# A fused hybrid decoder layer: other PSUM banks, buffers and order in the mixer stage, and later DRAM copies

## What was changed

- In the first nine blocks the squares of a norm are written to `mix_in` and wait for the mean of the block two before (`a_ms`); from block 9 on they go to `xb` and wait for the transpose, as before.
- Before slot 0, DVE and ScalarE do the same operations in another order; four of the eight scalings of W_o go behind block 8.
- The first part of the projections takes PSUM bank 7 in place of 2. In slots 29 to 31 W_o's output goes around banks 7, 1 and 2.
- On DVE, the product that makes z goes behind the third part (in the last slots, to the slot after); the third window difference goes to the slot after, ahead of attention.
- For block 32, the value rows for attention and those for the output have separate operations and semaphores.
- The prefills of y_prompt are issued later: prefill 2 behind the load of block 13, prefills 3 to 8 behind the loads of blocks 17, 19, 21, 24, 27 and 30.
- The copies of the requests' cached rows from DRAM to DRAM (`k_sample`, `v_sample`, `pool_sample`, `conv_sample`) are issued behind the row loads of the FFN's first group of four, not ahead of them.

```diff
--- before.py
+++ after.py
@@ -153,6 +153,7 @@
         s.g_ev = sem("g_ev")
         s.g_mm = sem("g_mm")
         s.v_sb = sem("v_sb")
+        s.kv_rows = sem("kv_rows")
         s.v_mm = sem("v_mm")
         s.k_halo = sem("k_halo")
         s.d_bias = sem("d_bias")
@@ -202,6 +203,7 @@
         s.z_mm = sem("z_mm")
         s.z0 = sem("z0")
         s.d_x = [sem("d_x0"), sem("d_x1"), sem("d_x2"), sem("d_x3")]
+        s.a_ms = sem("a_ms")
         s.a_sq = sem("a_sq")
         s.u_halo = sem("u_halo")
         s.scores = sem("scores")
@@ -220,7 +222,6 @@
         s.u0_zero = sem("u0_zero")
         s.q0_zero = sem("q0_zero")
         s.k0f = sem("k0f")
-        s.a_ms = sem("a_ms")
         s.a_rstd = sem("a_rstd")
         s.d_gpre = sem("d_gpre")
         s.den = sem("den")
@@ -434,7 +435,7 @@
 QKB = (3, 4)
 RING = (1, 2, 7)
 WOB = (1, 2)
-PARTB = (2, PTB, 7)
+PARTB = (7, PTB, 7)
 
 
 def super_of(B):
@@ -444,6 +445,17 @@
 def chunk_no(s, name):
 
     return 9 * (s - 1) + (FIRST_CHUNKS if s == 1 else CHUNKS).index(name)
+
+
+def wo_bank(p, half):
+    if p < 29:
+        return WOB[half]
+    return (PTB, PVB)[half] if p == NSLOT - 1 else (7, 1, 2)[(2 * (p - 29) + half) % 3]
+
+
+def late(p):
+
+    return p >= 29
 
 
 def v_column(B):
@@ -525,7 +537,7 @@
             st.ring[("v", B)] = bk
             claim(bk, s.v_sb, B)
         else:
-            bk, before = ring_bank(st, ("v", B), s.v_sb, B) if bk is None else take_bank(st, ("v", B), bk, s.v_sb, B)
+            bk, before = ring_bank(st, ("v", B), s.v_sb, B) if bk is None else take_bank(st, ("v", B), bk, *((s.kv_rows, 2) if B == 32 else (s.v_sb, B)))
             wait_bank(before)
         c0, c1 = (512, 768) if B == 32 else (640, 768)
         v0 = v_column(B)
@@ -612,7 +624,7 @@
             pe.wait_ge(s.mixT, p + 1)
         if p == 0 and half == 0:
             pe.wait_ge(s.wo_ready, 8)
-        bk, before = take_bank(st, ("wo", p, half), (WOB if p < NSLOT - 1 else (PTB, PVB))[half], s.z, 2 * p + half + 1)
+        bk, before = take_bank(st, ("wo", p, half), wo_bank(p, half), s.z, 2 * p + half + 1)
         wait_bank(before)
         for c in range(8):
             ins = pe.matmul(out=bank(t, bk), lhsT=t.mixT[:, c, :], rhs=t.W_o[:, c, half * 512:(half + 1) * 512],
@@ -769,9 +781,13 @@
 def mix_act(act, d, t, s, st):
     def a_sq(a):
         act.wait_ge(s.d_x[a % 4], 16 * (a // 4 + 1 + (a % 4 == 0) + (a == 33)))
-        if a >= 2:
+        if 2 <= a < 9:
+            act.wait_ge(s.a_ms, a - 1)
+        elif a >= 9:
             act.wait_ge(s.a_tr, a - 1)
-        act.activation(out=t.xb[a % 2][:], in_=t.x[a % 4][:], func=AF.Square, accum_out=t.ssq[a % 2][:, 0:1]).then_inc(s.a_sq, 1)
+
+        out = t.mix_in[a % 2][:] if a < 9 else t.xb[a % 2][:]
+        act.activation(out=out, in_=t.x[a % 4][:], func=AF.Square, accum_out=t.ssq[a % 2][:, 0:1]).then_inc(s.a_sq, 1)
 
     def evacuate(sn, name):
         n = chunk_no(sn, name)
@@ -887,19 +903,21 @@
             gs = slice(64 * g, 64 * g + 64)
             act.activation(out=t.q0z[gs, 4 * g + i, :], in_=ps[gs, 0:16], func=AF.Identity, bias=t.fm[gs, i:i + 1],
                            scale=1.0).then_inc(s.q0z, 1)
-    for name in ("k", "q0", "q1"):
-        evacuate(1, name)
+    evacuate(1, "k")
+    evacuate(1, "q0")
     a_sq(5)
-    for name in ("q2", "q3", "u3"):
-        evacuate(1, name)
+    evacuate(1, "q1")
+    evacuate(1, "q2")
     a_sq(6)
+    evacuate(1, "q3")
+    evacuate(1, "u3")
     exps(0, 0, (0, 1))
+    a_sq(7)
     evacuate(1, "u2")
-    a_sq(7)
     exps(0, 1, (0, 1))
-    sink_exp(0)
     evacuate(1, "u1")
     a_sq(8)
+    sink_exp(0)
     evacuate(1, "u0")
     a_sq(9)
     for p in range(NSLOT):
@@ -972,12 +990,14 @@
         ps = bank(t, st.ring[("v", B)])[:, v_column(B):]
         if B > 12:
             dve.wait_ge(s.pv, POS[B - 11] + 1)
-        if B == 32:
-            step(dve.tensor_tensor(out=t.kv_out[:, 128:256], in0=ps[:, 128:256], in1=t.b_v[:], op=ALU.add))
-            step(dve.tensor_tensor(out=t.kv_out[:, 0:128], in0=ps[:, 0:128], in1=t.b_k[:], op=ALU.add))
-            dve.tensor_copy(out=t.v[B % 12][:], in_=t.kv_out[:, 128:256]).then_inc(s.v_sb, 1)
-        else:
-            dve.tensor_tensor(out=t.v[B % 12][:], in0=ps[:, 0:128], in1=t.b_v[:], op=ALU.add).then_inc(s.v_sb, 1)
+        c0 = 128 if B == 32 else 0
+        dve.tensor_tensor(out=t.v[B % 12][:], in0=ps[:, c0:c0 + 128], in1=t.b_v[:], op=ALU.add).then_inc(s.v_sb, 1)
+
+    def kv_rows():
+
+        ps = bank(t, st.ring[("v", 32)])
+        dve.tensor_tensor(out=t.kv_out[:, 128:256], in0=ps[:, 128:256], in1=t.b_v[:], op=ALU.add).then_inc(s.kv_rows, 1)
+        dve.tensor_tensor(out=t.kv_out[:, 0:128], in0=ps[:, 0:128], in1=t.b_k[:], op=ALU.add).then_inc(s.kv_rows, 1)
 
     def score(p, half, j):
 
@@ -1157,9 +1177,9 @@
     a_evac(1)
     scale_win(6)
     scale_win(7)
-    a_mean(2)
     dve.wait_ge(s.row_tr, 2)
     dve.tensor_copy(out=t.cwb[:].rearrange("p c i -> p i c"), in_=bank(t, PTB)[:, 0:176].rearrange("p (i c) -> p i c", i=4)).then_inc(s.cw_sb, 1)
+    a_mean(2)
 
     step(dve.tensor_reduce(out=t.meta_rows[:], in_=t.ident_f[:, 112:128], axis=AX.X, op=ALU.add))
     a_scale(2)
@@ -1183,18 +1203,30 @@
     dve.tensor_tensor(out=t.W_pool[:].rearrange("p g e -> p (g e)"), in0=t.wp_in[:], in1=t.ps_bc[:], op=ALU.mult).then_inc(s.wpool, 1)
     dve.wait_ge(s.wpool, 1)
     dve.wait_ge(s.fm, 3)
-    for a in range(5, 9):
-        a_mean(a)
-        scale_wo(2 * a - 10)
-        a_scale(a)
-        scale_wo(2 * a - 9)
-        if a == 8:
-            for B in range(1, 5):
-                v_evac(B)
-        a_evac(a)
-        if a < 7:
-            for j in range(2):
-                score(0, a - 5, j)
+    a_mean(5)
+    a_scale(5)
+    scale_wo(0)
+    a_evac(5)
+    a_mean(6)
+    a_scale(6)
+    for j in range(2):
+        score(0, 0, j)
+    scale_wo(1)
+    scale_wo(2)
+    a_evac(6)
+    a_mean(7)
+    a_scale(7)
+    for j in range(2):
+        score(0, 1, j)
+    scale_wo(3)
+    a_evac(7)
+    a_mean(8)
+    a_scale(8)
+    for B in range(1, 5):
+        v_evac(B)
+    a_evac(8)
+    for c in range(4, 8):
+        scale_wo(c)
     a_mean(9)
     diff(1, 0)
     for p in range(NSLOT):
@@ -1214,6 +1246,8 @@
             mixT(p - 1)
         if p + 1 < NSLOT:
             score(p + 1, 0, 1)
+        if p > 1 and late(p - 1):
+            z_out(p - 2)
         if norm_of_slot(p) is not None:
             a_scale(norm_of_slot(p))
         recip(p)
@@ -1221,9 +1255,13 @@
             diff(1, 1)
             diff(1, 2)
         if bi == 0:
+            if p > 0:
+                diff(super_of(B), 2)
             diff(super_of(B), 3)
         attn(p)
         sample(p)
+        if p == 29:
+            kv_rows()
         if p + 1 < NSLOT:
             score(p + 1, 1, 0)
             score(p + 1, 1, 1)
@@ -1238,15 +1276,14 @@
             g_mean(p - 1)
         if norm_of_slot(p) is not None:
             a_evac(norm_of_slot(p))
+        part(2)
+        if p > 0 and not late(p):
+            z_out(p - 1)
         if norm_after_slot(p) is not None:
             a_mean(norm_after_slot(p))
-        if p > 0:
-            z_out(p - 1)
-        if sn is not None and bi == 3:
-            diff(sn, 2)
-        part(2)
     last = NSLOT - 1
     mixT(last)
+    z_out(last - 1)
     g_mean(last)
     z_out(last)
 
@@ -1420,7 +1457,7 @@
         if p == POS[30]:
             pool.wait_ge(s.pp_sb, 1)
             pool.dma_start(out=d.pool_prompt, in_=t.pp_sb[0:15, :]).then_inc(s.out_p, 16)
-            pool.wait_ge(s.v_sb, 32)
+            pool.wait_ge(s.kv_rows, 2)
             pool.dma_start(out=d.k_prompt, in_=t.kv_out[:, 0:128]).then_inc(s.out_p, 16)
             pool.dma_start(out=d.v_prompt, in_=t.kv_out[:, 128:256]).then_inc(s.out_p, 16)
             st.out_p += 3
@@ -1502,18 +1539,16 @@
     sp.dma_start(out=d.k_sample[:, 127, :], in_=t.z0[0:NS, 0:128]).then_inc(s.d_new, 16)
     sp.dma_start(out=d.v_sample[:, 127, :], in_=t.z0[0:NS, 128:256]).then_inc(s.d_new, 16)
     sp.dma_start(out=d.pool_sample[:, 14, :], in_=t.z0[0:NS, 256:768]).then_inc(s.d_new, 16)
+    load_x(13)
     prefill(2)
-    load_x(13)
-    load_x(14)
-    prefill(3)
-    for a in range(15, 33):
+    for a in range(14, 33):
         if a == 21:
             sp.wait_ge(s.s_out, 2)
             for h in range(8):
                 sp.dma_start(out=t.attn0[0:NS, h * 64:(h + 1) * 64], in_=t.o_hb[h * 16:(h + 1) * 16, :]).then_inc(s.d_attns, 16)
         load_x(a)
-        if a % 4 == 0 and a // 4 <= 8:
-            prefill(a // 4) if a // 4 > 3 else None
+        if a in (17, 19, 21, 24, 27, 30):
+            prefill((17, 19, 21, 24, 27, 30).index(a) + 3)
 
     sp.wait_ge(s.pool_mm, POS[0] + 1)
     sp.dma_start(out=t.g_pre_ffn_bc[:], in_=d.g_pre_ffn.partition_broadcast(128)).then_inc(s.d_gpre, 16)
@@ -1948,13 +1983,14 @@
     sp.wait_ge(s.d_z[0], z_dmas(NSLOT - 1))
     sp.wait_ge(s.d_z[1], z_dmas(NSLOT - 2))
```

(13 more changed lines are left out.)

## What the kernel has to compute

```python
h = rms_norm(x, g_pre_mix)
q, k, v, u = mixer_projection(h, w_in, b_in)            # 1024 -> 8 x 64 | 2 x 64 | 2 x 64 | 512
attn = window_attention_prompt(q, k, v, sinks, slopes)  # each token reads itself and the 128 before it
pool = multiscale_pool(u, 0, w_pool, pool_scale)        # trailing means over 2, 4, 8, 16, minus the token
mix = concat([rms_norm(attn, g_attn_out), rms_norm(pool, g_pool_out)]) @ w_o
x = x + rms_norm(mix, g_post_mix)
up = rms_norm(x, g_pre_ffn) @ w_up                      # 1024 -> 5632
c = conv_b + sum(up_ext[:, i:i + L] * conv_w[i] for i in range(3))
a = gelu(c[..., :2816]) * c[..., 2816:]
x = x + rms_norm(a @ w_down, g_post_ffn)
# also returned: the last 128 keys and values, 15 rows of u and 2 rows of up, of prompts and of requests;
# those of a request are its cached rows moved up by one, and the new row
```

## The kernel as it stood

| | |
|---|---|
| time, median of 3 runs | 1530.38 us (1528.97 to 1532.96) |
| the profiled execution, its own time | 1531.41 us |
| its span, slowest core (core 3) | 1530.4 us |
| spans of the 8 cores | 1516.5 to 1530.4 us |
| TensorE (PE) busy | 1396.9 us, 91% |
| VectorE (DVE) busy | 988.3 us, 65% |
| ScalarE (ACT) busy | 796.5 us, 52% |
| GpSimd (POOL) busy | 528.6 us, 35% |
| DMA | 123.40 MB, mean 81 GB/s |
| chain that ended last | PE 76%, DVE 6%, issue 6%, POOL 4%, DMA 3%, ACT 3% |

### One profiled run, no edit

One profiled execution on the slowest core, in us unless ns is written; L12 is line 12 of the kernel. 1 busy time (PEld: TensorE's weight loads), 2 busy tenths in 40 slices (PEclk: granted clock), 3 DMA queues, 4 the chain that ended last, 5 costly groups with the idle time before them and its releaser, 6 DMA issues.

```text
span 1530.4 us, 27937 instructions; the slowest of 8 cores (1516.5 to 1530.4 us)
## 1 busy us (share of the span) xinstructions
PE 1396.9 (91%) x8546; PEld 706.2 (46%) x8546; DVE 988.3 (65%) x1934; ACT 796.5 (52%) x1795; POOL 528.6 (35%) x619
## 2 busy tenths in 40 slices
PE   2686989898889669989999999999999999999997
PEld 2343555454545334444444444444445445444453
DVE  3565686677778647836846746746756756755871
ACT  1555676677778546625634634634634634634531
POOL 1334243354554434323322322323322322332321
PEclk9888899999999889999999999999999999999999
DMA  8599252567955469941031031031031031022004
GB/s 239 185 213 209 66 125 43 153 121 138 166 109 74 68 94 168 182 104 28 1 83 28 1 83 28 1 83 24 5 81 22 9 74 27 11 57 36 15 5 66
DMA packets 46498, 123.40 MB, mean 81 GB/s; under 512 B 13601, under 2 KB 23039, under 8 KB 46032
## 3 DMA queue, kind: packets, MB, share of 16 engines
q0 software_dynamic: 21584, 53.84, 23.9%
q1 hardware_dynamic: 24548, 67.68, 16.1%
q10 hardware_dynamic: 220, 0.09, 0.0%
HBM read 104.99 MB, written 54.24 MB: 104 GB/s over the span
## 4 chain that ended last, share of the span: by engine, by line
PE 76%; DVE 6%; issue 6%; POOL 4%; DMA 3%; ACT 3%; DVEq 0%; SPq 0%; POOLq 0%; ACTq 0%
PE ps L1591 40%; PE ps L1608 19%; PE ps L518 5%; PE ps L618 5%; DMA y_prompt<-z 2%; POOL win L1320 1%; ACT P L804 1%; DVE z L1056 1%; POOL win_tmp L1320 1%; PE ps L567 1%; POOL stat L1267 1%; DVE attn_sb L1013 1%; DMA x<-xp 1%; DVE mx L991 1%; PE ps L1577 1%
## 5 line engine op out<-in xcount | busy, mean ns | idle before, releaser
L1772 DVE SCALAR_TENSOR_TENSOR cc<-ps,cwb,cc 128x510 f32<-128x510 f32 x704 | 482.5, 743 | 162.8 <-ACT cc L1684 160.7
L1591 PE MATMUL ps<-xT,W_up 128*128 128x512 bf16 x2176 | 472.4, 379 | 1.2 <-DVE x1nT_m L1761 0.7
L1684 ACT ACTIVATE cc<-ps,cwb 128x510 f32<-128x510 f32 x352 | 274.2, 779 | 300.8 <-PE ps L1591 294.9
L1896 POOL TENSOR_TENSOR a_sb<-cc,cc 128x510 bf16<-128x510 f32 x176 | 225.8, 1283 | 432.9 <-ACT cc L1691 432.9
L1591 PEld LDWEIGHTS ps<-xT,W_up 128*128 128x128 bf16 x2176 | 212.6, 98 | 258.0 <-issue 2.2
L1608 PE MATMUL ps<-W_dn,a_sb 128*128 128x512 bf16 (+1 forms) x1408 | 308.6, 379 | 0.0
L1608 PEld LDWEIGHTS ps<-W_dn,a_sb 128*128 128x128 bf16 (+1 forms) x1408 | 149.7, 107 | 146.4 <-issue 1.3
L804 ACT ACTIVATE P<-ps,nm 128x256 bf16<-128x256 f32 (+2 forms) x264 | 121.1, 476 | 98.1 <-DVE nm L995 98.0
L1267 POOL TENSOR_TENSOR stat<-stat,mhalf 128x1 f32<-128x1 f32 (+1 forms) x103 | 66.6, 646 | 274.3 <-DVE stat L415 273.8
L518 PE MATMUL ps<-xT,W_in 128*128 128x512 bf16 x576 | 141.9, 392 | 14.9 <-DVE z L1056 13.8
L618 PE MATMUL ps<-W_o,mixT 128*128 128x512 bf16 x528 | 135.4, 403 | 21.8 <-DVE mixT L1043 21.7
(11 more groups left out here) (205 smaller groups left out, 1482.9 us busy)
## 6 DMA issues: line engine op xcount, KB each, us to landing
y_prompt<-z POOLq DMA_DIRECT2D x56, 512.0 KB, 5.7
x<-xp SPq DMA_DIRECT2D x32, 512.0 KB, 7.4
x_in<-y_prompt SPq DMA_DIRECT2D x28, 512.0 KB, 3.9
W_up<-w_up POOLq DMA_DIRECT2D x16, 384.0 KB, 7.1
W_dn<-w_down POOLq DMA_DIRECT2D x2, 2816.0 KB, 67.6
W_up<-w_in SPq DMA_DIRECT2D x8, 640.0 KB, 6.3
W_up<-w_o SPq DMA_DIRECT2D x8, 512.0 KB, 7.1
y_prompt<-z POOLq DMA_DIRECT2D x8, 504.0 KB, 5.5
```

What stands on the lines that cost most here:

```text
L1591: ins = pe.matmul(out=bank(t, bk), lhsT=up_weights(t, hv, j, c), rhs=t.x1nT[:, c, :], start=(c == 0), stop=(c == 7))
L1684: act.activation(out=t.cc[k % 2][hv][:, 0:WOUT], in_=bank(t, GV[k % 2][hv])[:, 2:512], func=AF.Identity, bias=t.cwb[:, ch, 3:4], scale=t.c ...
L1772: dve.scalar_tensor_tensor(out=c, in0=bank(t, GV[k % 2][hv])[:, i:i + WOUT], scalar=t.cwb[:, hv * NJ + j, i:i + 1], in1=c, op0=ALU.mult, o ...
L1896: pool.tensor_tensor(out=t.a_sb[:, j, 0:WOUT], in0=c[0][:, 0:WOUT], in1=c[1][:, 0:WOUT], op=ALU.mult).then_inc(s.a_mul, 1)
```

## Expected

The prediction took TensorE to be busy throughout the conv-FFN, so any gain lay in its mixer waits. Its terms were 6 + 8 + 8 + 3 = 25 us, less about 3, giving 1508 us, range 1492 to 1526.

## Measured

New time over old: 0.9912, so faster.

The changed kernel takes 1518.01 us, median of 4 runs (1514.53 to 1519.61), beside 1531.67 us for the kernel before: ratio 0.9912, interval 0.9889 to 0.9935, so 13.5 us less (interval 10.0 to 17.0). Ratios of all runs are of undisturbed executions, to the kernel before on the same chip.

What follows compares the result with a forecast made beforehand.

Steps and rivals of the forecast that it cites:

- that step: Mixer, transpose waiting for ScalarE's KT copy behind the first store into y_prompt: later third prefill saves 8 of 12.6 us.
- The opening: Mixer's opening blocks, seven transposes waiting 20.7 us for DVE's scaled rows: squares in another buffer and later W_o scalings save 6 us.
- The shared bank: Mixer projections waiting 13.8 us for z, whose bank they share: moving their first part to bank 7 saves 8 us.
- differences ahead of attention: Mixer, two window differences now ahead of attention: they cost about 3 us, taken off the sum of gains.
- the rival that the prediction named as its strongest: Mixer slots, DVE the limit: later z and differences delay work, waits only change names; about 1536 us; slower given 0.06.
- The last slots: Mixer's last four slots, W_o waiting for mixT (21.7 us in all): other banks and an earlier z save 3 us.
- The moved DRAM copies: Queue time freed under the W_dn load; TensorE loses only 4 us from 650 to 727 us, so counted 0.

## Afterwards

### Why the prediction was right in direction and too large

The forecast was 1508 us, 22 us less than before, with a range of 1492 to 1526 us; measured were 1518.0 us, 13.5 us less (ratio 0.9912, 0.9889 to 0.9935).

**The main cause.** The third and the fourth of eight copies of x into y_prompt no longer run beside the first store of the mixer. Before, the third was issued at 104 us on the slowest core, and the 512 KB store issued at 115 us landed 32.4 us later; ScalarE waited for that store, TensorE for ScalarE, and the way from slot 2 to slot 3 (a slot is one block's turn in the mixer) took 28.2 us on that core and 13.6 to 24.5 us on the others. With only these copies issued later it took 13.6 or 13.7 us on every core, and the kernel 0.9954 of the time before (0.9932 to 0.9975), 7.0 us less, about half of the whole gain. In the changed kernel the same store, with the second copy still beside it, lands 13.7 us after its issue; the next one, with no copy beside it, takes 5.9 us. So the store is slowed by copies that another engine issues: it comes from GpSimd, they come from SyncE. The Trainium skill, "DMA: Bandwidth & Descriptors", section "Issuing engines are not separate DMA queues", says that DMAs run on the same 16 engines and interleave, whichever engine issued them; the 32.4 and 13.7 us agree. The forecast named the third copy alone. The fourth was issued at 133 us, when the store had been under way for 18 us; what each of the two costs was not separated.

**The size of that step.** The forecast was 8 of the 12.6 us of TensorE's wait. In its place the step was larger: all of the wait went, 7.2 us on the median core, and on the core that had waited longest slot 2 to 3 became 14.7 us shorter. What the forecast left out is that the copies must run somewhere. With only the copies moved, the median core was 6.3 us ahead at slot 11 and 1.3 us at slot 20. That 7.0 us measured lie near the 8 of the forecast is therefore in part luck: a larger gain and a loss that was not counted. Copies 5 and 6 were issued 5 us apart, because SyncE first waits for the requests' attention and then issues a row of loads at once; on three cores TensorE stopped 4 to 7 us in the middle of a group of transposes that waits for nothing, and on four it stopped 2 to 4 us in a later group, with only copy 8 under way. With copies 5 to 8 back in their old places the stops were gone on all eight cores, and the FFN began at 558.9 us on the median core, not at 561.5. So the place of the copies makes the stops, but not simply that two of them meet. What the engine lacked in a stop the profile doesn't show; that it is an instruction that arrives late behind the copies fits, and is only argued. Whether the copies in these places make the slowest core faster stays open.

**The opening was the step that failed.** Forecast were 6 us from squares that no longer wait. The early blocks did come forward, block 7 by about 4 us, but block 8 by 1.4 us on average, since its norm hangs on GpSimd behind the pool's window sums that start no earlier than before (72.5 to 72.9 us, beside 71.6 to 73.3). Four scalings of W_o (2.7 us together) then stand ahead of slot 0 on DVE. Slot 0 came some 1.4 us later than before (98.2 to 98.6 us in four executions with the new opening, 96.2 to 97.6 in four with the old one), and with the opening put back the kernel took 0.9907 of the time before (0.9871 to 0.9943), no difference from the whole change that the times show. The forecast did name the window sums, but counted TensorE's waits in the opening and did not follow the chain to the engine that sets its end.

**The shared bank was counted too high.** Forecast were 8 us of 13.8, less 3 for differences ahead of attention (the forecast speaks of two; one of them stood there before): 5 us. The waits for z, the output of W_o, did vanish, 12.1 us on one core in the steady slots, but 9.3 us of them came back as waits for the next output of DVE, mixT; over eight cores the medians are 12.8 and 10.7 us. Net, with this part put back, the steady slots took 2.5 us longer, and the kernel 3.2 us, which is not clear of the noise (0.9933, 0.9904 to 0.9962, beside 0.9912). That was the rival that the prediction named as its strongest, waits that only change their names; it came true for about four fifths of the wait, and did not make the kernel slower.

**The last slots were counted too low.** Forecast were 3 us; put back alone, they cost 5.2 us (0.9946 to 0.9912, with intervals that just overlap), and the way from slot 28 to the FFN 4.0 us. The forecast called z earlier there; in VectorE's order its product comes later in these slots, behind mixT and not ahead of it. The wait for mixT was 13.2 us without and 7.5 us with the new banks and order, medians of eight cores. There are no projections and no norms any more in these slots, so that what is freed is not eaten up by DVE as it is in the steady ones fits, and is argued; banks and order were not tried apart.

**The moved DRAM copies** were counted as nothing, and in the time no gain is seen. With them put back into the shortened kernel it took 0.9881 of the time before (0.9859 to 0.9903), 4.7 us less than the whole change with intervals that overlap, although TensorE then waited up to 3.1 us for the W_down weights on four of eight cores.

Put together by runs on single parts, against the kernel before: 7.0 (copies of x) + 5.2 (last slots) + 3.2 (steady slots) - 0.8 (opening) - 4.7 (DRAM copies) = 9.9 us beside 13.5 measured, or 14.6 without the last term; the parts are known to some 3 to 7 us each, so the sum says no more than that nothing large is missing.

### What to carry to other kernels

Where an engine's waits are many, take off only what its releaser can give: a wait freed on an engine that is fed by another busy one can come back under the name of that engine's next output; here about a fifth of it was left as gain. A wait for a DMA that stands behind bulk copies went away whole once the copies left; but look up where the copies land, for they can cost time there too. Follow the chain to the last engine before counting on an earlier start, and compare such a start over several executions: here it moved by up to 6 us on one core while nothing ahead of it was changed.

### What the runs showed of the hardware

Two things were not expected. First, while copies of x into y_prompt (2 MB each, DRAM to DRAM) ran, TensorE stopped in the middle of a group, with no semaphore between its instructions: in one case 3 of 16 transposes were done, and the other 13 came 7.1 us later. In all profiled executions together there are 34 stops of more than 1.5 us that wait for nothing the profile shows, up to the FFN, none of them in the kernel before. Of these, 31 end within 0.8 us of the landing of a copy, the fifth (with the sixth behind it) or the eighth (alone). In 31 a 16 KB packet of the DMA queue that the profile calls "instruction" (q8) ends 0.7 to 1.5 us before TensorE goes on, while there are 33 such packets in 560 us on a core. That fits an instruction that is fetched late; which engine's instructions the packet carries, and what held it up, is not shown. With copies 5 to 8 in their old places no such stop was found on eight cores.

Second, the first FFN window has two lengths, 120.3 and 122.0 us on most cores, with the same waits of 4.0 or 4.1 us for the row norm in it. In the longer one the granted clock falls to 0.83 or 0.84 for one stretch of 10 us behind the waits. Core 1 of the changed kernel (121.8 us), then core 1 of the one with the last slots put back (120.3 us), same columns as the stretches above:

```profile
650.00:660.00 10.00, 9.95 (x45) 4.79 (x46) 3.47 (x6) 1.84 (x4) 2.02 (x3) 0.84 0.98 167
```

```profile
650.00:660.00 10.00, 9.04 (x48) 4.40 (x49) 4.27 (x8) 1.84 (x4) 2.02 (x3) 1.00 0.93 154
```

The first has more busy time for fewer matmuls. Full speed is the 2.4 GHz level, and a mean of 0.84 is a part of the stretch at the lower one. In the profiled executions all eight cores of the changed kernel had the longer window and two of eight of the kernel before; that is where 1.5 us of the table above went. What decides between the two was not tried.
